# A gating stage walked once over all tokens, or twice over half of them

## The diff under test

The gating stage goes over the 8 tiles twice: tokens 0 to 255, then 256 to 519. Each of the 16 steps has its own half of a two-bank accumulator. The high parts of the weights are loaded and made again for the second pass; the low parts of tiles 2 to 7 stay in six new buffers (`wlh`). The add to `hT` moves from VectorE to GpSimd. In step 12 the first half's root and reciprocal are taken, its two blocks of rows scaled by VectorE and sent; behind the last step three blocks are left.

```diff
-YSPLIT = 384
+YSPLIT = 448
+HSPLIT = (256, TT - 256)
...
+    wlh = [r(f"wlh{i}", [128, 1280], fr) for i in range(DC - 2)]
...
+            def load(sec, k, it, srcs, low=True):
                 u = unit(sec, k, it)
-                sp.wait_ge(lo_ready, u + 1)
+                if low:
+                    sp.wait_ge(lo_ready, u + 1)
+                else:
+                    sp.wait_ge(hi_ready, u - 1)
...
+            for n in range(2 * DC):
+                load("H", n, 0, [wpg_v[:, :, n % DC, :], wpl_v[:, :, n % DC, :]], low=n < DC + 2)
...
             for i in range(5):
-                for b in range(2):
-                    sp.wait_ge(y_scaled[b], i + 1)
+                if i < 2:
+                    sp.wait_ge(y_half, i + 1)
+                else:
+                    for b in range(2):
+                        sp.wait_ge(y_scaled[b], i - 1)
...
# TensorE
+            def gate_half(n):
+                h, j = n // DC, n % DC
+                low = wlo[j] if j < 2 else wlh[j - 2]
+                pe.wait_ge(hi_ready, unit("H", n, 0) + 1)
+                if h == 0:
+                    pe.wait_ge(lo_ready, unit("H", n, 0) + 3)
+                for a, chunks, w0, xh, xl in ((0, DC, 0, xbh, xbl), (1, 2, DC, pxh, pxl)):
+                    pe.wait_ge(acc_free[a], SEC["H"][2] // 2 + max(n - 1, 0))
+                    for c in range(chunks):
+                        if n == 0 and a == 0:
+                            if c == 7:
+                                mean_square(1)
+                            pe.wait_ge(xb_lo, 8 + c + 1)
+                        w = slice((w0 + c) * 128, (w0 + c + 1) * 128)
+                        for q, (wt, xx) in enumerate(((whi[n % 2], xh), (whi[n % 2], xl), (low, xh))):
+                            mm = pe.matmul(acc[a][:, n % 2, 0:HSPLIT[h]], wt[:, w], xx[:, c, tokens(n)],
+                                           start=c == 0 and q == 0, stop=c == chunks - 1 and q == 2)
+                    mm.then_inc(part_done, 1)
...
+            for n in range(2 * DC):
+                gate_half(n)
+                if n % DC and n % 2 == 0:
+                    y_pair(n // DC * 4 + n % DC // 2 - 1)
+                if n == DC:
+                    y_pair(3)
+                if n == DC + 2:
+                    pe.wait_ge(ssq_ready, 17 + DC)
+                    wait_misc(M_G, 0, 0, 0)
+                    token_sums(ssq, ((0, 0), (1, 128))).then_inc(misc_full, 1)
+            pe.wait_ge(ssq_ready, 17 + 2 * DC - 1)
+            wait_misc(M_G, 1, 0, 0)
+            token_sums(ssq, ((2, 256), (4, NT), (3, 384)), last=False)
+            y_pair(7, only=(0,))
             pe.wait_ge(sq_last, 1)
+            token_sums(tg[0], ((2, 0), (4, 256), (3, 128)), first=False).then_inc(misc_full, 1)
+            y_pair(7, only=(1,))
...
# ScalarE
+            for n in range(2 * DC):
+                w = HSPLIT[n // DC]
+                if n == 0:
+                    half_done(0, 1)
+                    hi("H", 2, 0)
+                    act.activation(ssx[:, 6:7], eps[:], ACT.Sigmoid)
+                if n == DC + 4:
+                    act.wait_ge(misc_full, M_G + 1)
+                    act.activation(rt[:, 0:2], mb[:, 0:2], ACT.Sqrt, bias=eps[:]).then_inc(misc_free, 1)
+                half_done(n, 0)
+                act.wait_ge(acc_free[0], SEC["H"][2] // 2 + n + 1)
+                if n > 1:
+                    act.wait_ge(acc_free[1], SEC["H"][2] // 2 + n - 1)
+                act.activation(sgg[n % 2][:, 0:w], tg[n % 2][:, 0:w], ACT.Sigmoid).then_inc(sig_ready, 1)
...
+                half_done(n, 1)
+                if 0 < n < 2 * DC - 2:
+                    hi("H", n + 2, 0)
+                act.wait_ge(h_new, n + 2)
+                act.activation(yT[:, n % DC, tokens(n)], hT[:, n % DC, tokens(n)], ACT.Copy,
+                               scale=vc[:, 32 + n % DC:33 + n % DC]).then_inc(y_ready, 1)
...
# VectorE
+            def low(n):
+                dve.wait_ge(hi_ready, unit("H", n, 0) + 1)
+                dve.tensor_tensor(wlh[n - 2][:], raw[n % 2][:, 0:1280], whi[n % 2][:, 0:1280].bitcast(fp),
+                                  SUB).then_inc(lo_ready, 1)
...
+            step(dve.reciprocal(rstd[:, 0:HSPLIT[0]], rstd[:, 0:HSPLIT[0]]))
+            for n in range(2 * DC):
+                w, j = HSPLIT[n // DC], n % DC
+                half_done(n, 0)
+                if n > 1:
+                    dve.wait_ge(sig_ready, 12 + n - 1)
+                dve.tensor_tensor(tg[n % 2][:, 0:w], acc[0][:, n % 2, 0:w], rstd[:, tokens(n)],
+                                  MUL).then_inc(acc_free[0], 1)
+                if n == 0:
+                    low(2)
+                half_done(n, 1)
+                dve.wait_ge(sig_ready, 12 + n + 1)
+                dve.wait_ge(h_new, max(n, 1))
+                dve.tensor_tensor(tp[n % 2][:, 0:w], acc[1][:, n % 2, 0:w], sgg[n % 2][:, 0:w],
+                                  MUL).then_inc(acc_free[1], 1)
...
+                if 0 < n < DC - 2:
+                    low(n + 2)
+                if n == 5:
+                    step(dve.reciprocal(rstd[:, HSPLIT[0]:TT], rstd[:, HSPLIT[0]:TT]))
+                if n == DC + 4:
+                    dve.wait_ge(misc_free, M_G + 1)
+                    dve.reciprocal(rt[:, 0:2], rt[:, 0:2]).then_inc(rt_ready, 1)
...
+                    for i in range(2):
+                        dve.tensor_scalar(ytok[:, i, :], ytok[:, i, :], rt[:, i:i + 1], None, MUL).then_inc(y_half, 1)
...
# GpSimd
+            for n in range(2 * DC - 1):
+                j, w = n % DC, HSPLIT[n // DC]
+                pool.wait_ge(acc_free[1], SEC["H"][2] // 2 + n + 1)
+                if n == 0:
+                    step(pool.memset(ssq[:], 0.0))
+                taken()
+                pool.tensor_tensor(hT[:, j, tokens(n)], hT[:, j, tokens(n)], tp[n % 2][:, 0:w], ADD).then_inc(h_new, 1)
+                pool.wait_ge(h_new, n + 2)
+                pool.wait_ge(ssq_ready, 17 + n)
+                taken()
+                step(pool.tensor_tensor(sqt[:, 0:w], hT[:, j, tokens(n)], hT[:, j, tokens(n)], MUL))
+                pool.tensor_tensor(ssq[:, tokens(n)], ssq[:, tokens(n)], sqt[:, 0:w], ADD).then_inc(ssq_ready, 1)
```

More of the change, by code:

```diff
@@ L241, in hybrid_layer @@
     ptok = at("ptok", [128, 5, PD], F0)
-    tg = r("tg", [128, TT])
-    sgg = r("sgg", [128, TT])
-    tp = r("tp", [128, TT])
+    tg = [r(f"tg{i}", [128, HSPLIT[1]]) for i in range(2)]
+    sgg = [r(f"sgg{i}", [128, HSPLIT[1]]) for i in range(2)]
+    tp = [r(f"tp{i}", [128, HSPLIT[1]]) for i in range(2)]
+    wlh = [r(f"wlh{i}", [128, 1280], fr) for i in range(DC - 2)]
     yT = r("yT", [128, DC, TT])
@@ L343, in hybrid_layer @@
         ys_taken = sem("ys_taken")
+        y_half = sem("y_half")
         y_scaled = [sem(f"y_scaled{i}") for i in range(2)]
@@ L368, in m4, with tokens @@
             return ap.rearrange("p (a b) -> p a b", a=4)
+        def tokens(n):
+            return slice(0, HSPLIT[0]) if n < DC else slice(HSPLIT[0], TT)
         def state(h2):
@@ L395, in _ @@
                 sp.dma_start(vrow[row:row + rows.shape[0], b, :], rows).then_inc(vec_loaded, 16)
-            def load(sec, k, it, srcs):
+            def load(sec, k, it, srcs, low=True):
                 u = unit(sec, k, it)
-                sp.wait_ge(lo_ready, u + 1)
+                if low:
+                    sp.wait_ge(lo_ready, u + 1)
+                else:
+                    sp.wait_ge(hi_ready, u - 1)
                 if len(srcs) == 1:
@@ L441, in _ @@
                     load("G", k, it, [wdn_v[:, FC // 2 * (k % 2):FC // 2 * (k % 2 + 1), it * 2 + k // 2, :]])
[L442 to L445, removed]
+            for n in range(2 * DC):
+                load("H", n, 0, [wpg_v[:, :, n % DC, :], wpl_v[:, :, n % DC, :]], low=n < DC + 2)
+                if n == 3:
                     for b in range(2):
@@ L820, in _ @@
                     conv_rows(2 * k + 1)
[L822 to L856, removed]
@@ L858, in token_sums @@
-            def token_sums(t, last):
-                for i in (0, 4, 1, 2, 3):
+            def gate_half(n):
[16 more added lines that the diff above has]
+                    mm.then_inc(part_done, 1)
@@ new lines, in y_pair @@
+            def y_pair(q, only=(0, 1)):
+                h, p = q // 4, q % 4
+                for jj in only:
+                    j = 2 * p + jj
+                    pe.wait_ge(y_ready, h * DC + j + 1)
+                    if jj == 0:
+                        pe.wait_ge(lv_free[q % 2], L_Y // 2 + q // 2)
+                    for i in range(2):
+                        at0 = i * 256 + jj * 128
+                        mm = pe.transpose(lvb[:, q % 2, at0:at0 + 128],
+                                          yT[:, j, h * 256 + i * 128:h * 256 + (i + 1) * 128], ident)
+                    if h == 1:
+                        pe.wait_ge(ys_taken, j // 4)
+                        mm = pe.transpose(ob[0:NS, (j % 4) * 128:(j % 4 + 1) * 128], yT[:, j, NT:TT], ident)
```

(94 more changed lines are left out.)

## What the kernel has to compute

```python
def _rmsnorm(x, g):
    xf = xf * lax.rsqrt(jnp.mean(xf * xf, axis=-1, keepdims=True) + EPS)
    return (xf * g.astype(jnp.float32)).astype(x.dtype)
...
    gate = jax.nn.sigmoid(_rmsnorm(h, g_ple) @ w_ple_gate)   # 1024 x 1024
    h = h + gate * (p @ w_ple)                               # p has 256 features
...
    y_prompt = _rmsnorm(hp, g_final)
    y_sample = _rmsnorm(hs, g_final)
```

## Baseline

| quantity | before |
|---|---|
| time, median of 3 runs | 919.34 us |
| time of the profiled execution | 919.76 us |
| its span | 917.9 us |
| TensorE (PE) busy | 906.6 us, 99% |
| VectorE (DVE) busy | 533.6 us, 58% |
| ScalarE (ACT) busy | 370.9 us, 40% |
| GpSimd (POOL) busy | 238.2 us, 26% |
| HBM read, written | 86.25 MB, 8.03 MB |
| first gating matmul, from the span's start | 843.35 us |
| last issue of an output row | 913.46 us |

### Profiler output for the unedited kernel

How to read it: one execution, slowest core, us unless ns; L and a number is a source line. 1 busy time by engine, 2 the same in 40 slices (tenths; PEclk the granted TensorE clock), 3 DMA queues, 4 the chain that set the end, 5 groups by cost and what they waited for, 6 DMA issues and landing times.

```text
span 917.9 us, 21087 instructions
## 1 busy us (share of the span) xinstructions
PE 906.6 (99%) x8016; PEld 895.8 (98%) x8016; DVE 533.6 (58%) x651; ACT 370.9 (40%) x511; POOL 238.2 (26%) x289
## 2 busy tenths in 40 slices
PE   9999999999999999999999999999999999999995
PEld 8999999999999999999999999999999999999995
DVE  6432278888765565665576666666666433435654
ACT  7323446646554555223343333333333222213433
POOL 0006087787111100004621111111111121213431
PEclk9999999999999999999999999999999999999998
DMA  7332533233245443633323333333333333332312
GB/s 227 100 93 86 184 94 99 61 92 102 70 129 157 116 130 107 194 119 101 92 70 94 91 91 91 91 91 91 91 91 109 96 94 94 94 92 68 106 34 94
DMA packets 176473, 94.75 MB, mean 103 GB/s; under 512 B 17888, under 2 KB 174960, under 8 KB 176016
## 3 DMA queue, kind: packets, MB, share of 16 engines
q1 hardware_dynamic: 149698, 80.61, 29.5%
q10 hardware_dynamic: 26736, 13.60, 5.4%
HBM read 86.25 MB, written 8.03 MB: 103 GB/s over the span
## 4 chain that ended last, share of the span: by engine, by line
PE 97%; DVE 1%; DMA 1%; ACT 0%; issue 0%; ACTq 0%; SPq 0%; DVEq 0%
PE acc L497 87%; PE lvb L635 1%; DMA xtok<-in_x_prompt 1%; PE lvb L497 1%; PE mb L745 0%; PE ob L671 0%; PE lvb L528 0%; PE lvb L631 0%; PE ob L724 0%; PE mb L728 0%; PE ob L723 0%; PE lvb L709 0%; PE ob L666 0%; PE lvb L581 0%; DVE sfull L1373 0%; PE lvb L833 0%
## 5 line engine op out<-in xcount | busy, mean ns | idle before, releaser
L889 ACT ACTIVATE whi<-raw 128x1024 fp32r<-128x1024 f32 (+2 forms) x132 | 146.8, 1112 | 364.8 <-PE acc L497 363.9
L1254 DVE TENSOR_TENSOR wlo<-raw,whi 128x1024 fp32r<-128x1024 f32 (+2 forms) x131 | 197.7, 1509 | 154.0 <-ACT whi L889 154.0
L497 PE MATMUL acc<-xah,whi 128*128 128x260 f32 x896 | 185.5, 288 | 0.2
L497 PE MATMUL acc<-xah,wlo 128*128 128x260 f32 x896 | 180.3, 283 | 0.0
L497 PE MATMUL acc<-xal,whi 128*128 128x260 f32 x896 | 179.9, 282 | 0.0
L497 PE MATMUL acc<-xbh,whi 128*128 128x260 f32 x816 | 165.0, 283 | 0.0
L497 PE MATMUL acc<-xbh,wlo 128*128 128x260 f32 x816 | 164.4, 283 | 0.0
L497 PE MATMUL acc<-xbl,whi 128*128 128x260 f32 x816 | 164.1, 283 | 0.0
L497 PEld LDWEIGHTS acc<-xah,whi 128*128 128x128 f32 x896 | 137.9, 188 | 2.3
L497 PEld LDWEIGHTS acc<-xah,wlo 128*128 128x128 f32 x896 | 137.9, 188 | 0.0
L497 PEld LDWEIGHTS acc<-xal,whi 128*128 128x128 f32 x896 | 137.9, 188 | 0.0
(11 more groups left out here) (307 smaller groups left out, 1172.5 us busy)
## 6 DMA issues: line engine op xcount, KB each, us to landing
raw<-in_w_in SPq DMA_DIRECT2D x96, 256.0 KB, 3.1
raw<-in_w_up SPq DMA_DIRECT2D x88, 256.0 KB, 3.1
raw<-in_w_down SPq DMA_DIRECT2D x16, 384.0 KB, 3.3
raw<-in_w_down SPq DMA_DIRECT2D x16, 320.0 KB, 3.7
raw<-in_w_out SPq DMA_DIRECT2D x16, 256.0 KB, 2.9
raw<-in_w_ple_gate SPq DMA_DIRECT2D x8, 512.0 KB, 3.7
x_transposed<-xstg SPq DMA_DIRECT2D x1, 2080.0 KB, 7.9
hT<-x_transposed ACTq DMA_DIRECT2D x1, 2080.0 KB, 8.8
```

Source lines behind the costliest of these rows:

```text
L497: mm = pe.matmul(sums[:, b, 0:HT], wt[slot][:, w], xx[:, c, b * HT:(b + 1) * HT], start=first and i == 0 and q == 0, stop=last and i == n ...
L889: act.activation(whi[k % 2][:, 0:n], raw[k % 2][:, 0:n], ACT.Copy).then_inc(hi_ready, 1)
L1254: dve.tensor_tensor(wlo[k % 2][:, 0:n], raw[k % 2][:, 0:n], whi[k % 2][:, 0:n].bitcast(fp), SUB).then_inc(lo_ready, 1)
```

## Expected

The prediction took TensorE to bound the kernel where the change acts. It summed +2.5 (start), +2.6 (first pass) and -3.6 (tail) to +1.5, so 920.9 us, range 917.4 to 924.3.

## On the chip

Run time stayed within half a per cent, up by 0.44%.

The changed kernel took 923.86 us (median of 5 executions, 922.91 to 924.89) against 919.34 us: a ratio of 1.0044, interval 1.0033 to 1.0055. Run once more later it gave 1.0055 (1.0040 to 1.0069). It is slower, by 4 to 5 us. The profiled execution of after (922.91 us) was the shortest of the five; its span is 921.1 us against 917.9.

The account below looks back on a forecast made before the run.

Parts of the forecast that it names:

- The start costs 2.5 us: Start of the stage: half the columns cover about 2.5 us, not 5.0, of GpSimd's last sum; TensorE idles 2.5 us more.
- The tail saves 3.6 us: After the last product: about 1.6 us saved before the first scaling, 2.0 us after it by fewer rows and bytes.
- A ring of VectorE's gate product, ScalarE's sigmoid, the high part and the low part: First pass, per weight tile: these four follow one another, 3.8 to 4.3 us, against TensorE's 3.8 with transposes.
- the hops: First pass: included with the durations of gate product, sigmoid, high part and low part in the estimated 3.8 to 4.3 us.
- the 2.6 forecast: First pass: a loss of 2.6 us over the first six split tiles, slow first round included.
- a slow first round: Start of the first pass: counted within the 2.6 us over six split tiles, with no size of its own.
- The strongest way to slower: First pass: low part keeps losing to GpSimd, ring stays at 4.5 us, 0.7 over TensorE's pace for six tiles: 923.0 us.
- TensorE's work does not shrink: Gating stage: both versions issue 480 matmuls and 40 transposes; 256 and 264 columns are as many as twice 260.

## Afterwards

### Why the prediction was right in its direction and too small

The forecast was 920.9 us (its sum, +1.5, gives 920.8), a small loss; the kernel measured 923.86, a loss of 4.5 us, and 0.55% in a second measurement. That is 0.4 us below the top of the forecast's range, and the loss is three times the one forecast; being slower by more than 0.2% had a chance of 0.40, and staying within 0.2% one of 0.43.

The main cause: in the gating stage TensorE waits, where it did not wait before, and for more than the shorter tail gives back. In the profiled execution the waits add up to 6.3 us, 2.47 of them ahead of the mean square and 3.28 in the first pass over the tokens; the stage grew by 7.33 us and the tail shrank by 3.56. With both of these waits' causes taken out (the mean square reading a settled tile, and no loads or splits of weights from step 2 on) the kernel took 919.19 us, a ratio of 0.9993 to the kernel before. With only the first taken out it took 922.19, with only the second 921.24.

- The start costs 2.5 us, because half a tile covers only half of the time to the end of GpSimd's last sum: right. The wait was 2.47 us. What the forecast left out: in one of the changed kernel's two profiles the granted clock fell to half behind this wait, and the next matmuls took 1.6 us longer.
- The tail saves 3.6 us, 1.6 of them before the first scaling: the sum came out, 3.56, but by luck, as its two parts missed in opposite directions. Up to the first scaling it saved 1.03 us and not 1.6, behind it 2.53 and not 2.0. The first part was too large because the `p` product that covers the last step's gate product and sigmoid is half as long too: the gate product began 1.24 us before the last product's end (903.93 against 905.17) and now begins 0.52 before it (911.41 against 911.93). From that gate product to the first scaling the time did fall by 1.75 us, 5.73 to 3.98.
- A ring of VectorE's gate product, ScalarE's sigmoid, the high part and the low part takes 3.8 to 4.3 us, as long as TensorE takes for a step or longer: this step failed. The ring went round in 3.62 us, as fast as TensorE. Beside GpSimd the low part took 1.58 us and not up to 2.23 (GpSimd's square was the one that stretched, from 0.61 to 1.62 us), and the hops that the forecast put on top added nothing: the four durations, 0.41, 0.42, 1.26 and 1.58, make 3.67. That the first pass lost 3.28 us, near the 2.6 forecast, is in part luck. One reason is a slow first round (1.70 us, and 0.25 at step 2), which the forecast names but does not size: ScalarE stood 2.42 us in its queue at a copy that waits for the add now on GpSimd, with the next sigmoid and split behind it. That is read from the rows; no run takes this wait away by itself. The other is one late weight load (1.33 us), which the forecast does not have. A load is now needed some 4 us after its issue and takes 3.6; before, a tile lasted 7.2 us. One that took 5.6 us stopped TensorE. With the loads of steps 4 to 15 left out the ratio to before fell from 1.0044 and 1.0055 to 1.0024.
- The strongest way to slower is a ring that stays at 4.5 us, which gives 923.0 us: near the measured time, but not what happened, as the ring took 3.62. By the forecast's own terms, 0.7 us for six tiles in place of the 2.6, it would also have been 922.4.
- TensorE's work does not shrink: right, but it grew where it counts. Transposes and row sums that had stood behind the last product are now between the steps (0.6 us), and 480 matmuls of 256 and 264 columns took 0.4 us more than 480 of 260. A wait in the second pass (0.55 us, for a copy of ScalarE) had no term in the sum either.

The missing terms of the last point, 1.5 us, and the 0.7 by which the first pass cost more than forecast lead from the forecast +1.5 to +3.7, where the profile has +3.8 for stage and tail. The median lies above that execution; whether later loads or the clock make the others longer was not shown.

### What to carry to other kernels

When a stage is cut into steps half as long, everything that a step used to cover halves with it: list what ran in the shadow of the first long step (here a 2.3 us sum) and of each load (3.6 us to land, and sometimes 5.6), and compare each with the new step, not with the stage's mean. An in-order engine that gets a new wait early in the stage holds back what stands behind it, so look at the first round by itself. A shorter tail counts only against what is moved ahead of it.

### What the runs showed of the hardware

A wait of TensorE of 2.3 us was followed by half the granted clock (1.2 GHz) in three of the four profiles that had it. With the weight loads of steps 4 to 15 left out, the clock was 0.50 from 848 to 850 us; with loads and splits left out from step 2 on, 0.50 from 850 to 852; in the changed kernel's second profile, 0.58 and 0.56 in these two stretches. In the changed kernel's first profile, with the same 2.31 us, the clock stayed at 1.00 (2.4 GHz), and so it did where spare matmuls stood in the wait. What decides between the two is not shown.

VectorE and GpSimd do not slow each other evenly. The low part ran from 864.79 to 866.37; GpSimd's square, begun at 865.23, ended at 866.85, 0.48 us behind it, where it takes 0.61 alone. At the start of the stage it was the other way round: GpSimd's square ran from 844.11 to 845.16, and the low part, begun at 844.29, ended at 846.52, 1.36 us behind the square, where it takes 1.48 alone. In both, the one that began first took about its time alone (1.58 against 1.48; 1.05, as alone), and the other ended about its own time behind it. The Trainium skill, "SBUF — State Buffer", section "SBUF: two separate sides", says that the two share a pair of ports as "an exclusive lock, not a bandwidth split", held for a whole instruction when VectorE reads two operands from SBUF, as the low part does, and GpSimd reads SBUF too; these rows agree. By that, the price for VectorE depends on who comes first, and in the ring VectorE mostly was.

In the changed kernel's first profile one packet of instructions (0.02 MB) took 2.1 us on a DMA engine, and the weight load beside it landed 2.0 us later than the median. In the three other profiles of kernels that load all weights in two passes (the changed kernel's second, the one without the wait at the start, the one with the wait filled) the latest load of the first pass, 5.8, 5.8 and 6.9 us, had one such packet in its stretch too. With the loads of steps 4 to 15 left out, the packet of that stretch took 0.9 us, so load and packet slow each other, as far as these rows go. That the packet delays the load is argued from this and not shown by a run of its own. The Trainium skill, "DMA: Bandwidth & Descriptors", section "Queues, rings and completion order", says that a DMA engine takes turns between its queues packet by packet, which fits a load that waits for its share on one engine.
